# Dense experts with the token tile standing in TensorE, one bank per token tile, and transposed activations

## What was changed

In the five dense experts per layer that had standing weights, the token tile now stands and 512 weight columns move. Chunk f1 holds the first half of the contraction of gate and up, chunk f2 the second half, as for the sparse experts. Token tile t has one bank with gate and up side by side, both chunks in it; tile 0 takes f1 and f2, then tile 1 takes both again. The activations come out with tokens on the partitions; the routing weight is then one value per partition, a scalar operand of VectorE's second product, and `weights`, its bank copies, the split of its operand and `weighed` go. The activations are turned by four TensorE transposes per expert, and ScalarE's copy of the turned bank is the high half, VectorE's subtraction the low half. Expert 1 has its weight put on at once for tile 1 and afterwards for tile 0; the last expert is turned in two halves, one per token tile.

```diff
-                def weights(pair):
-
-                    if pair == 0:
-                        eng.wait_ge(com_split, nth(pe, com_split))
-                    ps = open_bank(eng, ("cb", l, "moe", pair))
-                    for a in range(2):
-                        c = place_of(dense_at[2 * pair + a])
-                        row = permR[:, c:c + 1].to_broadcast([N_EXP, P])
-                        mm(ps[:, a * S:(a + 1) * S], row, comR[:, 0, :], start=True, stop=False)
-                        last = mm(ps[:, a * S:(a + 1) * S], row, comR[:, 1, :], start=False, stop=True)
-                    last.then_inc(*fills(("cb", l, "moe", pair)))
...
+                def dense_front(i, first=None, second=None, between=None):
+
+                    half, tiles_ = KT // 2, {}
+                    for t in range(T):
+                        key = ("gu", l, i, t)
+                        ps = open_bank(eng, key)
+                        for c in range(2):
+                            if t == 0:
+                                parts = [(HID * a, HID, (name, l, whose(i), half * c, half * (c + 1)))
+                                         for a, name in enumerate(("moe_w_gate_2", "moe_w_up_2"))]
+                                tiles_[c] = [a.rearrange("p (k n) -> p k n", k=half) for a in next_split(
+                                    eng, parts, ("gu", l, i, T - 1), CW, spare(i, c), by_scalar(("f1", "f2")[c], i))]
+                                noted(("f1", "f2")[c], i)
+                            w_h, w_l = tiles_[c]
+                            for k in range(half):
+                                kk = half * c + k
+                                for n, (h, w) in enumerate(((hH, w_h), (hH, w_l), (hL, w_h))):
+                                    last = mm(ps[:, :], h[:, kk, t * P:(t + 1) * P], w[:, k, :], start=kk == 0 and n == 0,
+                                              stop=kk == KT - 1 and n == 2)
+                            if (t, c) == (0, 0) and first is not None:
+                                first()
+                            if (t, c) == (1, 0) and second is not None:
+                                second()
+                        last.then_inc(*fills(key))
+                        if t == 0 and between is not None:
+                            between()
+
+                def front(i, first=None, second=None, between=None):
 
                     who = whose(i)
                     if dense(i):
-                        columns(("g", l, i), [(0, HID, ("moe_w_gate_2", l, who, 0, KT))], spare=spare(i, 0),
-                                scalar=by_scalar("f1", i), mid=first)
-                        noted("f1", i)
-                        for job in between:
-                            job()
-                        columns(("u", l, i), [(0, HID, ("moe_w_up_2", l, who, 0, KT))], spare=spare(i, 1),
-                                scalar=by_scalar("f2", i), mid=second)
-                        noted("f2", i)
+                        dense_front(i, first, second, between)
...
+                def turn_dense(i, key, ts_):
+
+                    h = hid[nth_dense[i] % 2]
+                    for t in ts_:
+                        eng.wait_ge(*emptied_at(("gu", l, i, t)))
+                    if i == 1:
+                        eng.wait_ge(first_weighed, nth(pe, first_weighed))
+                    ps = open_bank(eng, key)
+                    for t in ts_:
+                        for c in range(CT):
+                            last = nc.tensor.transpose(ps[:, c * S + t * P:c * S + (t + 1) * P],
+                                                       h[:, t * HID + c * P:t * HID + (c + 1) * P], ident)
+                    last.then_inc(*fills(key))
+
                 def turn(i):
 
+                    if dense(i):
+                        turn_dense(i, ("ht", l, i), range(T))
+                        return
...
-                    if i:
-                        eng.wait_ge(h_ready, nth(pe, h_ready))
-                    else:
-                        eng.wait_ge(*emptied_at(("ht", l, 0)))
+                    if not ends_all:
+                        eng.wait_ge(*emptied_at(("ht", l, i)))
                     for t in range(T):
+                        if ends_all:
+                            eng.wait_ge(*emptied_at(("ht", l, i, t)))
...
-                front(1, None, None, (ranks,))
+                front(1, None, None, ranks)
                 gathers(0, 8)
                 combine()
                 turn_first()
                 gathers(8, 16)
-                down(0, lambda: weights(0))
+                down(0)
 
                 def placed_weights():
 
-                    weights(1)
-                    weights(2)
                     compose()
+                    turn(1)
 
                 front(2, placed_weights, slot_weights)
                 turn_selections()
                 down(1)
                 for i in range(3, N_EXP):
-                    front(i, None if dense(i - 1) else (lambda: turn(i - 1)))
+                    front(i, lambda: turn(i - 1), (lambda: turn_dense(i, ("ht", l, i, 0), (0,))) if i == N_EXP - 1 else None)
                     for q in range(2):
                         if i == last_of[q] + 2:
                             for t in range(T):
                                 for half in range(2):
                                     scatter(q, t, half)
                     down(i - 1)
+                turn_dense(N_EXP - 1, ("ht", l, N_EXP - 1, 1), (1,))
                 down(N_EXP - 1)
...
-                def gate_of(i):
-
-                    if nth_dense[i] >= 3:
-                        eng.wait_ge(h_ready, nth(ac, h_ready))
-                    eng.wait_ge(*filled_at(("g", l, i)))
-                    ps = banks[items[("g", l, i)][0]]
-                    act(hid[nth_dense[i] % 2], ps[:, :], ACT.Tanh, scale=0.5).then_inc(g_tanh, 1)
+                def gate_of(i, t):
+
+                    eng.wait_ge(*filled_at(("gu", l, i, t)))
+                    ps = banks[items[("gu", l, i, t)][0]]
+                    act(hid[nth_dense[i] % 2][:, t * HID:(t + 1) * HID], ps[:, 0:HID], ACT.Tanh, scale=0.5).then_inc(g_tanh, 1)
                     eng.wait_ge(g_tanh, own(g_tanh))
+
+                def turned_high(i, key, of_tile):
+
+                    n = nth_dense[i]
+                    eng.wait_ge(*filled_at(key))
+                    if n >= 2:
+                        eng.wait_ge(*done_at(split_of("dn", l, dense_at[n - 2])))
+                    act(of_tile(hidR[:, n % 2, 0, :]), of_tile(banks[items[key][0]][:, :]), ACT.Copy).then_inc(hs_high, 1)
+                    eng.wait_ge(hs_high, own(hs_high))
...
+                    elif i < N_EXP - 1:
+                        turned_high(i, ("ht", l, i), whole)
+                    else:
+                        for t in range(T):
+                            turned_high(i, ("ht", l, i, t), lambda a: tile_of(a, t))
                     if i + 1 < N_EXP and dense(i + 1):
-                        gate_of(i + 1)
+                        gate_of(i + 1, 0)
                     high("f1", i + 2)
+                    if i + 1 < N_EXP and dense(i + 1):
+                        gate_of(i + 1, 1)
...
-                def gate_part(i):
-
-                    h = hid[nth_dense[i] % 2]
+                def gated(i, t, weight):
+
+                    key = ("gu", l, i, t)
+                    h, ps = hid[nth_dense[i] % 2][:, t * HID:(t + 1) * HID], banks[items[key][0]]
                     eng.wait_ge(g_tanh, nth(ve, g_tanh))
-                    eng.wait_ge(*filled_at(("g", l, i)))
-                    stt(h, h, 1.0, banks[items[("g", l, i)][0]][:, :], ALU.add, ALU.mult).then_inc(*empties(("g", l, i)))
-                    eng.wait_ge(*emptied_at(("g", l, i)))
-
-                def up_part(i):
-
-                    h = hid[nth_dense[i] % 2]
-                    eng.wait_ge(*filled_at(("u", l, i)))
-                    tt(h, h, banks[items[("u", l, i)][0]][:, :], ALU.mult).then_inc(*empties(("u", l, i)))
-                    eng.wait_ge(*emptied_at(("u", l, i)))
-
-                gate_part(1)
+                    eng.wait_ge(*filled_at(key))
+                    stt(h, h, 1.0, ps[:, 0:HID], ALU.add, ALU.mult).then_inc(ve_done, 1)
+                    eng.wait_ge(ve_done, own(ve_done))
+                    up = ps[:, HID:2 * HID]
+                    ins = tt(h, h, up, ALU.mult) if weight is None else stt(h, h, weight, up, ALU.mult, ALU.mult)
+                    ins.then_inc(*empties(key))
+                    eng.wait_ge(*emptied_at(key))
+
+                gated(1, 0, None)
...
-                    up_part(i)
-                    weighed(i)
-
-                def weighed(i):
-
-                    n = nth_dense[i]
-                    h = hid[n % 2]
-                    if n % 2 == 0 or n == 1:
-                        eng.wait_ge(*emptied_at(("cb", l, "moe", n // 2)))
```

(89 more changed lines are left out.)

## What the kernel has to compute

```python
def hierarchical_moe(x, w_grp, b_grp, w_rt, b_rt, w_gate, w_up, w_down):
    p_grp = jax.nn.softmax((x @ w_grp + b_grp).astype(jnp.float32), axis=-1)
    g = jnp.argmax(p_grp, axis=-1)
    w_g = jnp.max(p_grp, axis=-1)
    ...
    w_e = jax.nn.softmax(top_val, axis=-1) * w_g[..., None]
    ...
    combine = jnp.sum(jax.nn.one_hot(expert_id, N_EXPERTS, dtype=jnp.float32) * w_e[..., None], axis=2)

    def per_sequence(args):
        xs, cs = args
        h = jax.nn.silu(jnp.einsum('sd,edf->sef', xs, w_gate)) * jnp.einsum('sd,edf->sef', xs, w_up)
        return jnp.einsum('sef,efd->sd', h * cs[..., None].astype(h.dtype), w_down)
```

## The kernel as it stood

| | before |
|---|---|
| median of 3 executions | 1369.62 us (1369.6 to 1370.35) |
| profiled execution, its span | 1371.0 us |
| TensorE matmul busy | 1334.5 us (97%) |
| TensorE weight load busy | 1201.5 us (88%) |
| VectorE busy | 1067.8 us (78%) |
| ScalarE busy | 666.4 us (49%) |
| granted TensorE clock | 9 of 9 tenths in all 40 slices |
| first expert stage | about 816 to 1022 us of the span |
| second expert stage | to the end of the span |

### Its profile

How to read it: one execution, slowest core, us unless ns; L and a number is a source line. 1 busy time by engine, 2 the same in 40 slices (tenths; PEclk the granted TensorE clock), 3 DMA queues, 4 the chain that set the end, 5 groups by cost and what they waited for, 6 DMA issues and landing times.

```text
span 1371.0 us, 22833 instructions
## 1 busy us (share of the span) xinstructions
PE 1334.5 (97%) x9190; PEld 1201.5 (88%) x9190; DVE 1067.8 (78%) x1395; ACT 666.4 (49%) x907; POOL 61.2 (4%) x90
## 2 busy tenths in 40 slices
PE   6999999998999999999999999999999999999997
PEld 6999899997999999998898689888889978988886
DVE  6887698677887889768877887687887568768786
ACT  3534464444433375444312855566651276556663
POOL 1020100003000000000200400000000000000000
PEclk9999999999999999999999999999999999999999
DMA  8544644554454543543764043798865514478792
GB/s 270 154 154 155 225 163 157 187 176 138 126 183 148 190 154 124 185 164 124 235 188 141 8 150 118 257 304 277 298 224 185 185 32 153 134 257 304 264 313 79
DMA packets 195064, 249.66 MB, mean 182 GB/s; under 512 B 5850, under 2 KB 168922, under 8 KB 194960
## 3 DMA queue, kind: packets, MB, share of 16 engines
q1 hardware_dynamic: 189200, 227.66, 50.6%
q0 software_dynamic: 5072, 18.73, 3.8%
q10 hardware_dynamic: 688, 1.82, 0.3%
HBM read 246.09 MB, written 2.10 MB: 181 GB/s over the span
## 4 chain that ended last, share of the span: by engine, by line
PE 82%; DVE 13%; ACT 1%; issue 1%; DMA 1%; POOL 1%; SPq 0%; DVEq 0%; ACTq 0%; POOLq 0%
PE bank L531 39%; PE bank L1179 8%; PE bank L563 7%; PE bank L1238 5%; PE bank L1216 4%; PE bank L790 4%; DVE wL L2116 3%; PE bank L617 2%; DVE proj L2294 1%; PE bank L665 1%; DVE wH L2114 1%; PE bank L1084 1%; PE bank L686 1%; PE bank L1260 1%; DMA ring<-in_w_in 1%
## 5 line engine op out<-in xcount | busy, mean ns | idle before, releaser
L531 PE MATMUL bank<-hH,wH 128*128 128x256 f32 x1624 | 466.8, 287 | 4.0 <-DVE wL L2116 3.8
L531 PE MATMUL bank<-hL,wH 128*128 128x256 f32 x1624 | 460.3, 283 | 0.0
L531 PE MATMUL bank<-hH,wL 128*128 128x256 f32 x1488 | 421.7, 283 | 0.0
L2116 DVE TENSOR_TENSOR wL<-ring,wH 128x2048 fp32r<-128x2048 f32 x156 | 356.9, 2291 | 40.8 <-ACT wH L1940 23.1
L531 PEld LDWEIGHTS bank<-hH,wH 128*128 128x128 f32 x1624 | 312.3, 192 | 12.1 <-DVE wL L2116 5.9
L531 PEld LDWEIGHTS bank<-hL,wH 128*128 128x128 f32 x1624 | 312.4, 192 | 0.8 <-issue 0.2
L531 PEld LDWEIGHTS bank<-hH,wL 128*128 128x128 f32 x1488 | 286.3, 192 | 0.0
L1940 ACT ACTIVATE wH<-ring 128x2048 fp32r<-128x2048 f32 x53 | 101.8, 1921 | 15.1 <-PE bank L563 10.1
L1624 ACT ACTIVATE big<-bank 128x512 f32<-128x512 f32 x40 | 23.9, 598 | 112.4 <-PE bank L531 112.3
L1667 ACT ACTIVATE wH<-ring 128x2048 fp32r<-128x2048 f32 x36 | 68.7, 1908 | 0.1
L2294 DVE SCALAR_TENSOR_TENSOR proj<-convs,PC,proj 128x256 f32<-128x256 f32 x120 | 58.1, 484 | 4.0
(11 more groups left out here) (518 smaller groups left out, 2571.7 us busy)
## 6 DMA issues: line engine op xcount, KB each, us to landing
ring<-in_w_gate SPq DMA_DIRECT2D x40, 1024.0 KB, 5.1
ring<-in_w_in SPq DMA_DIRECT2D x34, 1024.0 KB, 5.5
ring<-in_moe_w_down SPq DMA_DIRECT2D x29, 1024.0 KB, 6.3
ring<-in_moe_w_gate SPq DMA_DIRECT2D x27, 512.0 KB, 4.8
ring<-in_moe_w_up SPq DMA_DIRECT2D x27, 512.0 KB, 5.8
ring<-in_sb_w_in SPq DMA_DIRECT2D x9, 1024.0 KB, 5.1
ring<-in_w_out SPq DMA_DIRECT2D x8, 1024.0 KB, 5.1
ring<-in_ab_w_in SPq DMA_DIRECT2D x8, 1024.0 KB, 5.9
```

Of the source, the lines that this page charges most:

```text
L531: last = mm(ps[:, m * CW:m * CW + (width if token_major else S)], a, b, start=k == 0 and i == 0, stop=k == KT - 1 and i == 2)
L2116: tt(low, raw_w, high, ALU.subtract).then_inc(split_ready, 1)
```

## Expected

TensorE was taken to set the time: 1369.6 us plus 13.4 of new waits (6.7 a layer) less 4 of TensorE work gave 1379, taken as 1378 us, range 1371.5 to 1382.5.

## Measured

Change in run time: +1.6%.

| | before | changed |
|---|---|---|
| median of the timed executions | 1369.98 us (4) | 1392.38 us (1390.71 to 1395.72, 4) |
| ratio to before | | 1.0158, 95% interval 1.0143 to 1.0173 |
| profiled execution, its span | 1371.0 us | 1388.9 us |
| TensorE matmul busy, instructions | 1334.5 us, 9190 | 1334.4 us, 8726 |

The account below looks back on a forecast made before the run.

Parts of the forecast that it names:

- That TensorE sets the time, and that less TensorE work would be worth its time: Expert stages: TensorE matmuls run without idle time; shorter fronts save 0.4 to 0.7 us in each of ten, about 5 us.
- The four transposes of a dense expert: Ten dense experts: four added TensorE transposes each, under 0.12 us apiece plus an opening, giving 4 us back.
- the products that spread the routing weights: TensorE: six products per pair go, 12 a layer at 0.12 us, saving 3 us in all.
- The net of -4 us: TensorE work over the whole kernel: about 5 and 3 us saved, 4 us of transposes added, net about -4 us.
- Expert 1's second chunk: Expert 1's front, each layer: chunk wanted after 12 products, VectorE's low half late behind the routing chain; 3.3 us wait.
- Expert 2's second chunk: Next dense expert's front, each layer: chunk lands in the gathers' tile, low half ready after it is wanted; 1.5 us wait.
- The last expert: Last expert's down products, each layer: transposed activations evicted behind the copies of the last group sum; 1.9 us wait.
- waits might hide one another: Sum of the terms: 1378 us taken in place of 1379, since a wait may partly hide another.
- The strongest way to the other side, slack under the waits: New waits overlap with missed slack, leaving only the shorter TensorE work: 1366 us; chance of faster 0.1.

## Review

### Why the prediction was right in direction and too small by more than half

The main cause of the measured slowdown, 22.4 us where 8.4 were forecast, is that TensorE, which had no idle time in the expert stages, now waits at two places of each layer for work that stands too late in the programs of VectorE and ScalarE, and runs at half clock for a while after most of these waits. With the order repaired at both places the kernel took 1372.61 us against 1372.03 before (ratio 1.0006, 0.9994 to 1.0018), against 1392.38 with the change as it was. What is left of the change, its savings and its costs together, is level with the kernel before.

- **That TensorE sets the time, and that less TensorE work would be worth its time: held, but smaller in the net.** A front of the middle of the sequence went from 11.71 us (902.77 to 914.48) to 11.17 (905.16 to 916.33): 0.54 saved, where 0.4 to 0.7 were forecast. The four transposes of a dense expert inside a sparse front cost 0.48 us (5.93 against 5.45 us for the front). From the first sparse front to the last expert's, with three dense fronts and 14 transposes in it, the two kernels take 137.1 and 137.2 us, so there the saving of a front and its transposes cancel. What is gained stands mostly where the products that spread the routing weights went: the down product of expert 0, with four of them in it, went from 6.45 us (847.48 to 853.93) to 5.60 (850.49 to 856.09). These are four per pair, where the forecast says six, and 12 a layer, as its sum has it. The net of -4 us was forecast for the whole; what the waits and the clock below leave for it is about -3.
- **Expert 1's second chunk, forecast at 3.3 us per layer: right, 3.05 and 3.04.** The weights of a front come in two chunks. The second is now wanted after 12 products instead of after half of the front, and VectorE has its low half only behind the chain that works out the routing. With the first chunk taken by both token tiles before the second, both waits went.
- **Expert 2's second chunk, forecast at 1.5 us per layer: 0.46 and 0.42.** It lands in a tile that the gathers use first, so it is cast late, as forecast. The mechanism held; the term was three times too big.
- **The last expert, forecast at 1.9 us per layer: 4.70, and this is the step of the sum that failed most.** The down products of the last expert wait for its activations, which TensorE transposes one token tile at a time and ScalarE and VectorE then split into high and low halves. The forecast saw the low half of tile 0 queued behind that of the last group sum, and put nothing for the rest of the two queues. What it saw is real: it is what was left, 2.13 and 1.89 us, once the cast of the last down weights stood ahead of the tanh of tile 1. It did not see that this cast, and VectorE's split of these weights in front of the gating of tile 1, now stood behind the whole front. Before, ScalarE's tanh of that expert needed the gate bank alone, full at half of the front, and the casts followed at 1006.97, with TensorE in the front until 1011.82; after, the cast starts at 1014.46, behind a wait of ScalarE of 5.34 us. The cast itself kept its place: a tanh of tile 1 that needs the end of the front was put ahead of it. With the cast moved and tile 0's halves ahead of the group sum's, the wait went altogether.
- **The clock behind the waits: put at nothing in the forecast, 5.4 us in the runs.** The 12 products after the wait in expert 1's front took 4.44 us in the first layer (832.84 to 837.28) and 2.85 in the second, and the 12 of the last expert 4.30 and 5.27 instead of 2.88. That is 5.4 us of the 20. With the waits filled by products of a zero tile TensorE resumed as late as without them, but at full clock, and the stretch from the first dense front to the last scatter was 5.4 us shorter. The granted clock of the two levels, 2.4 and 1.2 GHz, shows in the spacing of 512-column products: 0.23 and 0.43 us. The Trainium skill, "TensorE: Matmul & The Clock Gate", section "Wait — 56ns, not 53.3ns?", gives 215.7 and 426.7 ns from start to start for back-to-back matmuls of 512 columns. The rows agree at the lower level and are some 6% longer at the upper one, for these fp32 products with a weight load each.
- **The ledger of the 20 us** lost between the first dense front and the last scatter: waits of 3.05 + 3.04 + 4.70 + 4.70 = 15.5; half clock 5.4; a bank wait in the gathers 1.1, forecast by nobody; expert 2's chunk 0.9; sum 22.9, less about 3 of TensorE work saved. The medians differ by 22.4 us, the profiled spans by 17.9, since the profiled execution of the changed kernel was 2.05 us early when the change began. The 2.4 us between 20 and the 22.4 of the medians are not explained. The forecast had 13.4 us of waits less 4 of work, 9.4 in all; against that the last expert is 5.6 us more, the clock 5.4, the bank wait 1.1 and the smaller saving 1, while the chunks of experts 1 and 2 are 2.6 less. Then it took off 1 us because waits might hide one another; no run shows them doing so.
- **The strongest way to the other side, slack under the waits: did not happen.** The 1366 us that it gave were not reached even with both waits repaired. In the repaired kernel 2.7 us of bank wait in the gathers and 1.6 us for expert 2's chunk stay, and these are of the size of the saving in work: its stretch from the first dense front to the last scatter is 1.3 us longer than before.

### What to carry to other kernels

When a chunk of weights is cut another way (half the contraction of two matrices instead of all of one), go through every consumer that waits on "the front is half done". The second chunk is wanted sooner, and whatever stands behind the wait for the last result in another engine's queue comes later, even if it needs nothing of that result. Price each such queue item, not only the work that was added. And where the busiest engine was without gaps, a new gap is to be priced with the clock behind it: here 5.4 us on top of 15.5 us of waits.

### What the runs showed of the hardware that had not been expected

- TensorE's granted clock fell to the lower level, 1.2 GHz, in or just behind waits of 3.05 and 4.70 us: in the changed kernel at 833.8 to 837.2 (the wait ended at 832.84), 1021.5 to 1024.9 (the wait ended at 1021.45) and 1369.6 to 1376.5 (the wait ended at 1370.58). The profile's row of slices shows 9 for the first two all the same. Not after every one: the 3.04 us wait of the second layer's first dense front left the 12 products behind it at 2.85 us (1183.60 to 1186.45), full speed. The Trainium skill, "TensorE: Matmul & The Clock Gate", section "Why this matters for your kernels", warns that idle gaps between bursts of matmuls bring the half rate back. The trace agrees in three of four places, and the run with filled waits had a granted clock of 1.00 at all three places.
- The length of a wait alone did not decide. With the first chunk of expert 1 taken by both token tiles, the clock was halved at 1201.9 to 1205.3, behind a wait of 1.24 us; with the last down weights cast ahead, at 1366.2 to 1369.6 behind one of 1.89 us, but not behind those of 2.13 and 2.18 us in the same execution. So the clock behind one certain wait could not be forecast from its length here.
- Products with a standing tile of zeros, which add nothing, keep the clock up: 33 of them per layer made the stretch from the first dense front to the last scatter 5.4 us shorter, with the waits as long as they were.
